# A two-half gather and a reordered second pass in the first expert layer of a two-block kernel

## The edit

Two halves, and a new order of the second pass.

The rows of `x` are gathered for the first eight experts only (columns 0 to 255) before the first pass, into banks 4 to 7, and for the other eight after the third pass's products; the one-hot matrix is made in two halves too. The first pass starts on a count of five signals instead of the release of eight banks. Passes two and three are written out straight ("a" and "b") ahead of the loop, which now runs five times. The second pass's gate products stand right behind the first pass's up products, with the turning of the first pass's hidden rows in their middle, and its loads are moved in the same way. The gathered rows lie by stream, so a `pick` is two copies; the sum of the layer lies in H, and chunk 15 goes to another place, in the space of the gathered rows.

```diff
-        XE = area(0, KT, 2 * NE * CAP)
+
+        XE = area(0, 2, KT, NE * CAP)
-        MACC = [area(8192, KT, 2 * S), area(0, KT, S)]
+        MACC = [H[:, :, :], area(0, KT, S)]
...
-        IREP, GREP, IC, GC = area(14152, P), area(14280, P), area(14408, NE), area(14424, NE)
+        IREP, GREP, IC, GC = area(13128, P), area(13256, P), area(12288, NE), area(12304, NE)
+        PMB = area(13952, 2, S)
...
+        XCUR_A = SX[:, 0:KT * P]
...
-        EARLY = [{6: "sx", 7: "hot_c", 12: 10240, 13: "h0", 14: "h1", 15: 8192},
+        PEELED = [("a", "b"), ()]
...
+        EARLY = [{6: "sx", 7: "hot_c", 12: 10240, 13: "h0", 14: "h1", 15: "xe"},
...
+            if place == "xe":
+                return XE[:, 0, 4 * row:4 * row + 4, S:2 * S]
...
-            return XE[:, k, :].rearrange("p (e s c) -> p e s c", s=2, c=CAP)[:, :, s, :]
-
-        def xcur_view(s):
-
-            return XCUR.rearrange("p (k e s c) -> p k e s c", e=2, s=2, c=CAP)[:, :, :, s, :]
+            return XE[:, s, k, :].rearrange("p (e c) -> p e c", c=CAP)
+
+        def xcur_view(s, xcur=XCUR):
+
+            return xcur.rearrange("p (k e s c) -> p k e s c", e=2, s=2, c=CAP)[:, :, :, s, :]
...
+                def gather_x(half, banks):
+
+
+                    for j in range(4):
+                        b = fill(f"xh{half}.{j}", banks[j])
+                        for n in range(2):
+                            for t in range(2):
+                                mm(bank[b][:, n * S:(n + 1) * S], TM[:, t, paired(2 * j + n)],
+                                   PMB[:, t, :] if half else PM[:, t, 0:S], n == 0 and t == 0, t == 1,
+                                   full[b] if n == 1 and t == 1 else None)
...
                     if l == 0:
                         gather_all(1, 5, KT, (4, 5, 6, 7))
-                        index_rows(0, 0, 0)
-                        gather_all(0, 0, KT, range(8))
+                        index_rows(0, 0, 0, 0, S)
+                        emptied(pe, "ib0.0")
+                        for t in range(2):
+                            for g in range(2):
+                                emptied(pe, f"tm0.{t}{g}")
+                        gather_x(0, (4, 5, 6, 7))
+                        index_rows(0, 0, 3, S, 512)
...
-                    slot_rows(l, 6)
+                    slot_rows(l, (2, 6)[l])
...
-                    def by_weights(name, b0, left, i):
...
                         for q in range(4):
+                            if q == 2 and between is not None:
+                                between()
                             ws = [weights_of_pass(i) for _ in range(groups)]
...
-                    def scatter(i):
-
-                        emptied(pe, f"m{l}.ya", i)
-                        emptied(pe, f"m{l}.yb", i)
-                        pe.wait_ge(pg_ready, before + 1 + i)
+                    def scatter(pre, i, n):
...
-                    def up(pre, i):
+                    def up(pre, i, n=None):
 
                         if l == 1:
                             emptied(pe, f"{pre}x0", i)
                             emptied(pe, f"{pre}x1", i)
-                        elif i is None:
-                            for k in range(KT):
-                                emptied(pe, f"xe0.0{k}")
-                            pe.wait_ge(sig("xcur_c"), 1)
+                        elif n is None:
+                            pe.wait_ge(sig("xcur_first"), 5)
                         else:
-                            pe.wait_ge(xcur_ready, 1 + i)
-                        by_weights(f"{pre}h1", 0, XCUR, i)
-                        by_weights(f"{pre}h3", 2, XCUR, i)
+                            pe.wait_ge(xcur_ready, 1 + n)
+                        if pre != "m0.a.":
+                            by_weights(f"{pre}h1", 0, XCUR, i)
+                        by_weights(f"{pre}h3", 2, XCUR_A if pre == "m0.a." else XCUR, i)
 
                     up(f"m{l}.p.", None)
-                    turn_hidden(f"m{l}.p.", None)
-
-                    with pe.Fori(0, passes - 1) as i:
-                        loads.loop(i, groups)
+                    if l == 0:
+                        pe.wait_ge(xcur_ready, 1)
+                        by_weights("m0.a.h1", 0, XCUR_A, None, lambda: turn_hidden("m0.p.", None))
+                    else:
+                        turn_hidden("m1.p.", None)
+
+                    def one_round(pre, i, n):
+
                         if l == 1:
                             for half in range(2):
                                 fill(f"m1.x{half}", 4 + half, i, STEP[4 + half])
-                            pe.wait_ge(sig("picked"), 1 + i)
+                            pe.wait_ge(sig("picked"), 1 + n)
                             gather_pass("m1.x", lambda t: PMC[:, t * P:(t + 1) * P])
                         else:
                             for b in (4, 5):
-                                pe.wait_ge(free[b], takes[b] + STEP[b] * i)
-                        by_weights(f"m{l}.y", 6, HIDT, i)
-                        up(f"m{l}.", i)
-                        scatter(i)
-                        turn_hidden(f"m{l}.", i)
-                    loads.end(passes - 1)
+                                pe.wait_ge(free[b], takes[b] if i is None else takes[b] + STEP[b] * i)
+                        by_weights(f"{pre}y", 6, HIDT, i)
+                        up(pre, i, n)
+                        scatter(pre, i, n)
+                        turn_hidden(pre, i)
+
+                    for n, name in enumerate(PEELED[l]):
+                        one_round(f"m{l}.{name}.", None, n)
+                    if l == 0:
+                        emptied(pe, "ib0.rest")
+                        gather_x(1, (0, 1, 2, 3))
+                    peeled = len(PEELED[l])
+                    rounds = passes - 1 - peeled
+                    with pe.Fori(0, rounds) as i:
+                        loads.loop(i, groups)
+                        one_round(f"m{l}.", i, i + peeled)
+                    loads.end(rounds)
...
-                        ins = ts(PM[:, 2 * s + t, c0:c1], bank[b][:, c0:c1], const("iota_p")[:, t:t + 1], ALU.is_equal)
+                        hot = PMB[:, t, :] if l == 0 and c0 else PM[:, 2 * s + t, c0:c1]
+                        ins = ts(hot, bank[b][:, c0:c1], const("iota_p")[:, t:t + 1], ALU.is_equal)
...
-                    if s == 0:
-                        dve.tensor_copy(xcur_view(0)[:, k], v[:, 0:2, :])
...
+                def gathered_x(j):
+
+                    b = filled(dve, f"xh0.{j}")
+                    v, pair = halves(b), slice(2 * j, 2 * j + 2)
+                    dve.tensor_copy(xcur_view(0)[:, pair], v[:, :, 0:64].rearrange("p k (e c) -> p k e c", c=CAP)).then_inc(sig("xcur_first"), 1)
+                    dve.tensor_copy(XE[:, 0, pair, 0:S], v).then_inc(free[b], 1)
...
-                    one_hots(l, 0, *((0, 512) if l == 0 else (0, P)))
+                    one_hots(l, 0, 0, (S, P)[l])
                     if l == 0:
-                        for k in range(1, KT, 2):
-                            gathered(0, k)
+                        gathered_x(1)
+                        gathered_x(3)
+                        one_hots(0, 0, S, 512)
...
-                    def pick(n):
+                    def pick(n, first=False):
 
 
                         if l == 0:
-                            dve.tensor_copy(XCUR.rearrange("p (k c) -> p k c", c=P),
-                                            XE[:, :, bass.ds(n * P, P)]).then_inc(xcur_ready, 1)
+                            for s in range(2):
+                                ins = dve.tensor_copy(xcur_view(s, XCUR_A) if first else xcur_view(s), XE[:, s, :, bass.ds(n * 64, 64)]
+                                                      .rearrange("p k (e c) -> p k e c", c=CAP))
+                            ins.then_inc(xcur_ready, 1)
...
-                    def accumulate(i):
+                    def accumulate(pre, i):
                         for k in range(KT):
-                            b = filled(dve, f"m{l}.f{k}", i)
+                            b = filled(dve, f"{pre}f{k}", i)
                             tt(MACC[l][:, k, :], MACC[l][:, k, :], bank[b][:, 0:nt], ALU.add).then_inc(free[b], 1)
 
+                    if l == 0:
+                        emptied(dve, "xh0.0")
+                        emptied(dve, "xh0.2")
+                        filled(dve, "m0.p.h1b")
+                        pick(1, True)
                     gated_hidden(f"m{l}.p.", None)
                     turned_hidden(f"m{l}.p.", None)
                     step(dve.memset(MACC[l], 0.0))
                     one_hot(0)
-                    with dve.Fori(0, passes - 1) as i:
-                        pick(i + 1)
+                    def one_round(pre, i, n):
+
+                        if pre != "m0.a.":
+                            pick(n + 1)
                         if l == 1:
                             b = filled(dve, "m1.x1", i)
```

(116 more changed lines are left out.)

## What the kernel has to compute

```python
N_EXPERTS, EC_CAPACITY_FACTOR = 16, 2        # D_MODEL = EXPERT_FF = 1024
def expert_choice_ffn(h, w_router, w1, w3, w2):
    B, T, _ = h.shape
    cap = (EC_CAPACITY_FACTOR * T) // N_EXPERTS      # 32 rows for each expert
    aff = jax.nn.softmax((h @ w_router).astype(jnp.float32), axis=-1)
    gate, idx = lax.top_k(jnp.swapaxes(aff, 1, 2), cap)
    xe = h[bidx, idx]                                # the gathered rows
    hid = jax.nn.silu(einsum(xe, w1)) * einsum(xe, w3)   # gate and up products
    ye = einsum(hid, w2) * gate[..., None]               # down product
    return jnp.zeros_like(h).at[bidx, idx].add(ye)
...
x = x + g2 * expert_choice_ffn(h2, moe_router[l], moe_w1[l], moe_w3[l], moe_w2[l])
if need_ctx:                                         # the first layer only
    xc = xc + g2c * expert_choice_ffn(hc2, ...)
```

## The kernel as it stood

| what | before |
|---|---|
| time, median of 3 runs | 2921.58 us (2919.12 to 2923.42) |
| the profiled execution's own time | 2920.33 us |
| span of its trace | 2918.1 us |
| PE busy, share of the span | 2617.6 us, 90% |
| DVE, ACT busy | 620.2 us, 443.2 us |
| DMA moved | 700.85 MB, mean 240 GB/s |
| chain that ended last | PE 73%, DMA 21%, DVE 4% |

### Profiler output for the unedited kernel

The page is one execution under the profiler, slowest core; times in us unless marked ns, Lnnn a source line. Parts: engine busy times, 40 slices in busy tenths (PEclk is TensorE's granted clock), DMA queues, the critical chain, the costliest instruction groups (busy, mean ns, idle before and its releaser), DMA issues.

```text
span 2918.1 us, 29910 instructions
## 1 busy us (share of the span) xinstructions
PE 2617.6 (90%) x12443; PEld 1817.5 (62%) x12443; DVE 620.2 (21%) x1319; ACT 443.2 (15%) x765; POOL 43.8 (2%) x55
## 2 busy tenths in 40 slices
PE   8999899999999999999999999888889988656656
PEld 7887688888888878888876553333334755212212
DVE  2011321013102231113134641111113153000002
ACT  1001310013002320003223520000002132000001
POOL 0000000000000011000000100000000000000000
PEclk9999999999999999999999999999999999788887
DMA  9447584465447477444422147999998216999997
GB/s 305 151 152 238 180 275 150 153 202 188 146 156 245 152 245 181 152 144 151 144 89 85 58 148 318 422 422 422 422 422 293 102 44 240 422 421 422 422 422 303
DMA packets 277469, 700.85 MB, mean 240 GB/s; under 512 B 16696, under 2 KB 199144, under 8 KB 230184
## 3 DMA queue, kind: packets, MB, share of 16 engines
q1 hardware_dynamic: 270320, 686.99, 63.8%
q10 hardware_dynamic: 4944, 8.07, 0.9%
q0 software_dynamic: 2112, 4.46, 0.8%
HBM read 695.30 MB, written 4.06 MB: 240 GB/s over the span
## 4 chain that ended last, share of the span: by engine, by line
PE 73%; DMA 21%; DVE 4%; issue 1%; SPq 1%; ACT 1%; ACTq 0%; DVEq 0%
PE bank L530 71%; DMA ring<-moe_w 20%; PE bank L539 2%; SPq L2867 1%; DVE AR L1527 0%; DVE AR L1530 0%; DVE AR L1539 0%; ACT AR L2316 0%; DVE H L1530 0%; DVE XC L1533 0%; DMA cst<-const 0%; DVE AR L1533 0%; DVE AR L1920 0%; DMA AR<-vec 0%; ACT L2316 0%
## 5 line engine op out<-in xcount | busy, mean ns | idle before, releaser
L530 PE MATMUL bank<-H,ring 128*128 128x256 f32 (+1 forms) x5120 | 1149.6, 385 | 20.0 <-ACT H L2316 8.1
L530 PEld LDWEIGHTS bank<-H,ring 128*128 128x128 f32 (+1 forms) x5120 | 968.9, 190 | 188.8 <-issue 46.7
L530 PE MATMUL bank<-ring,AR 128*64 128x512 f32 (+1 forms) x2960 | 576.8, 697 | 214.0 <-DMA ring<-moe_w 203.1
L530 PEld LDWEIGHTS bank<-ring,AR 128*64 128x64 f32 (+1 forms) x2960 | 189.6, 139 | 582.8 <-issue 567.0
L530 PE MATMUL bank<-AR,ring 128*128 128x256 f32 (+2 forms) x1504 | 333.2, 380 | 5.1 <-DVE AR L1539 5.1
L530 PE MATMUL bank<-AR 128*64 128x256 f32 (+14 forms) x1152 | 308.6, 441 | 19.1 <-DVE AR L2237 6.2
L530 PEld LDWEIGHTS bank<-AR,ring 128*128 128x128 f32 (+2 forms) x1504 | 283.7, 189 | 47.7 <-DVE AR L1539 5.6
L2316 ACT ACTIVATE AR<-bank 128x512 f32<-128x512 f32 (+3 forms) x199 | 115.9, 586 | 1233.3 <-PE bank L530 828.9
L1527 DVE TENSOR_TENSOR AR<-bank,AR 128x512 f32<-128x512 f32 (+2 forms) x105 | 72.3, 689 | 831.6 <-PE bank L530 789.9
L530 PEld LDWEIGHTS bank<-AR 128*128 128x128 f32 (+7 forms) x1152 | 162.4, 185 | 124.7 <-issue 91.9
L2316 ACT ACTIVATE AR<-AR 128x512 f32<-128x512 f32 (+6 forms) x157 | 97.3, 644 | 869.3 <-DVE AR L1527 788.1
(11 more groups left out here) (116 smaller groups left out, 578.1 us busy)
## 6 DMA issues: line engine op xcount, KB each, us to landing
ring<-moe_w SPq DMA_DIRECT2D x368, 1024.0 KB, 16.0
ring<-ffn_w SPq DMA_DIRECT2D x132, 1024.0 KB, 5.3
ring<-ada_w SPq DMA_DIRECT2D x48, 1024.0 KB, 5.2
ring<-m_w_in SPq DMA_DIRECT2D x26, 1024.0 KB, 10.0
ring<-even_w_in SPq DMA_DIRECT2D x24, 1024.0 KB, 5.1
AR<-moe_w SPq DMA_DIRECT2D x18, 512.0 KB, 6.7
ring<-m_w_out SPq DMA_DIRECT2D x8, 1024.0 KB, 9.1
ring<-ple_gate SPq DMA_DIRECT2D x8, 1024.0 KB, 5.1
```

The source lines that it names most:

```text
L530: ins = pe.matmul(o, lhsT, rhs, start=start, stop=stop, skip_group_check=True)
```

## A guess before measuring

The prediction took expert-weight loads to bound the kernel where the change acts. First hole 7.7 + 0.7 us and second hole 2.5 us summed to 10.9 us, nothing given back: 2910.7 us, range 2905.5 to 2917.

## Timing with the edit

About level: a run takes 0.48% less time than it did.

The kernel took 2908.36 us (median of 5 runs, 2906.38 to 2910.32) against 2923.42 us before (5 runs, 2919.12 to 2924.42). The ratio is 0.9952, 95% interval 0.9941 to 0.9964, so 10.5 to 17.2 us were gained. The profiled executions took 2909.43 and 2920.33 us, spans 2907.3 and 2918.1 us: the two traces differ by 10.8 us, and that much they can explain.

The account below looks back on a forecast made before the run.

Parts of the forecast that it names:

- That idle load time is what the layer can lose: Expert layer, bound by weight loads: it ends earlier only by as much as idle DMA time disappears.
- First hole: Idle loads around the first pass's start, DMA share 0.07 in 1750 to 1760 us: first release some 8.4 us sooner.
- The halved gather: Ahead of the first pass: the gather of 15.40 us is halved, giving 7.7 us.
- the one-hot build: Ahead of the first pass: the build of 1.41 us is halved, giving 0.7 us.
- the earlier start signal and the shorter index product: At the first pass's start: together they give about what the second index product costs.
- filling a part of the hole: First hole: chunk 15 fills part of the idle load time that is left; no size given.
- Second hole: Idle 5.3 us of loads in 1790 to 1800 us: second-pass gate products bring a release about 2.5 us sooner.
- Nothing given back: Expert layer: none of the 10.9 us is lost again to the gather's other half or a pick's second copy.
- where TensorE waits for loads anyway: Place of the gather's second half, 7.7 us: hidden in load waits, with the ring holding 12 chunks ahead.
- The slower outcome: Second half, evictions and longer picks exposed, early release lost: about 2931 us; slower by over 0.2% had chance 0.05.

## Review

### Why the prediction was right, and where a term was off

The main cause: the first expert layer is bound by the loads of its weights, and the change lets the first buffers of the ring through which they come be released 8.2 us sooner, because only half of x's rows are gathered ahead of the first pass. The first load behind the gather is issued 16.01 us instead of 24.20 behind the index product, the product that opens the gather of x's rows; the layer is counted from there to the last pass's down products. With that half-gather and the second pass in its old order, the layer was 8.55 us shorter (450.28 against 458.83 us) and the kernel took 2912.4 us against 2922.43. With the new order and all of x's rows gathered first, the first load came 24.16 us behind the index product again, and the layer was only 2.7 to 3.3 us shorter. The whole change made the layer 10.85 us shorter; the gate products of the second pass, moved up behind the first pass's up products, are the other 2.3 us. All these runs have the second and third pass written out straight and the new layout of the gathered rows, which were not run by themselves.

- **That idle load time is what the layer can lose** was the frame of the forecast, and it holds. The loads had two holes before: one around the start of the first pass (15.6 us idle in 1740 to 1765 us, and after the change 8.45 us in 1740 to 1760) and one between the first pass and the second (5.35 us idle in 1790 to 1800 us, and after the change 2.2 us in 1780 to 1790). So 10.3 us of idle loads went, and the layer became 10.85 us shorter. Behind the holes the loads ran at about 422 GB/s in both kernels, so idle time was the only thing left to take. The Trainium skill, "Perfetto Trace Analysis", section Engine Utilization (Roofline), puts the 16 DMA engines of a core at about 435 GB/s together; the trace agrees with 421 to 425 GB/s at a share of 1.01.
- **First hole: 8.4 us forecast, 8.2 measured inside the layer** (the first load was issued 24.20 us after the index product before, 16.01 after). The mechanism held and the total came out, but the terms did not. The halved gather was to give 7.7 us, half of 15.40; it gave 6.53 (15.40 to 8.87 us). The gather starts at a granted clock of 0.72 in 1740 to 1745 us before, 0.69 after, and what this costs was not halved: at full clock a half takes 7.08 us, as the second half shows, so by estimate 1.2 us of the 15.40 and 1.8 us of the 8.87 belong to the slow start. On the other side, the index product and the one-hot build together became 1.05 us shorter (2.71 to 1.66 us), where 0.7 was put down for the build, and the first pass starts 0.91 us behind the gather's end instead of 1.54, where the earlier start signal and the shorter index product were to do no more than pay for the second index product. The three make up 8.2 us. That the sum is so near is in part luck: a term 1.2 us too large and 1.0 us put at nothing cancel.
- **Chunk 15, the weight chunk whose early place the change moves, filling a part of the hole** was mentioned and not counted, and rightly: issued only after the gather, it left the layer at 447.66 us against 447.98.
- **Second hole: 2.5 us forecast**, because the second pass's gate products use the ring with no wait for the first pass's hidden rows to be turned. So it is: the first products that use the ring there come 27.51 us behind the first pass's start instead of 30.47, 2.96 us sooner. The forecast's 2.5 came with no working, so its nearness says little. The idle time in the hole fell by 3.15 us (5.35 to 2.2); in the layer's length the order is worth 2.3 us on top of the half-gather and 2.7 to 3.3 us alone.
- **Nothing given back** was right for the layer. The second half of the gather, 7.08 us of TensorE time, left the loads at a share of 1.02. But "where TensorE waits for loads anyway" promised more room than there is: done twice, it cost 4.08 us and left the loads idle for 3.6. The slack left was about 3 us. The slower outcome, about 2931 us if the second half and its copies were exposed, did not come; 7.7 us on 2921.58 are 2929.3, and no row gives the rest of it.
- **The time.** 2910.7 us was forecast, 10.9 us below the 2921.58 us of three runs of before, and 2908.36 was measured. The two traces differ by 10.8 us, the medians by 15.1, with an interval of 10.5 to 17.2: the forecast gain lies in it near its lower end. Against the 22 runs of before made beside the experiments (2922.43 us) the gain is 14.1 us. That the medians differ by more than the traces was not traced to anything; the profiled execution of before was 3.1 us faster than its median, and that of after 1.1 us slower.

What the forecast did not have is the tail behind the layer. With the new order of the second pass alone the layer was 2.7 to 3.3 us shorter and the kernel no faster (2922.26 against 2922.43 us): in two executions the attention layer behind it lost 1.4 and 2.9 us, as products after a wait ran longer at the lower clock, and the stores of the output lost 1.75 us. Whether the order itself brings that stays open. With the whole change the part behind the layer was 719.64 us against 719.26, so there nothing was lost.

### What to carry to other kernels

In a stage bound by loads, add up the idle time of the loads by stretches and ask for each hole which release ends it; work moved from ahead of that release to any place behind it is free as long as the buffers ahead last, and that room is finite (here, by an estimate from one run with the moved work done twice, about 10 us of TensorE work at that place, of which the moved half took 7). Two such holes can be closed one by one, and their gains nearly add (in the layer 8.55 and about 3.0 us alone, 10.85 together). A halved piece of work that starts at a low clock does not become half as long (here 8.87 us of 15.40).

### What the runs showed of the hardware beyond that

In the attention layer behind, after the same idle 5.13 us of TensorE, the same 16 products took 5.01 us before, 5.29 with the whole change, and 6.62 and 6.42 in two executions of the kernel with the new order alone; 16 of the same form ahead of the wait took 3.67. In the slow ones the granted clock stood at 0.50, the lower of its two levels, for longer. Eight later products took 5.38 us in one of these two executions, at a clock of 0.64, and 3.68 in the other, at 1.00. The Trainium skill, "TensorE: Matmul & The Clock Gate", Part 1 (The HAM clock gate), says that how many products run cold varies from run to run of one kernel; the trace agrees: the two executions of that one kernel differ by 1.55 us in this stretch (119.56 and 118.01 us). A shift of a few microseconds upstream can thus be hidden in the total, and the length of the stage itself shows better what a change does there.

The four stores of the output took 1.81 us to issue before, 1.82 with the whole change, and 3.56 us in both executions with the order alone, though nothing near them was changed; the runs do not show why.
